# A hybrid decoder layer on 8 cores: HGRN values from score sums over x, weight landing places by page, products read bank by bank

### What does this kernel compute?

```python
D_MODEL, SEQ, MIX_WIDTH, D_FF = 1024, 512, 512, 4096   # 8 heads x 64 (SB), 4 heads x 128 (HGRN)
h = rms_norm(x, g0)
(rg_x, sb_q, sb_k, sb_v, hg_q, hg_f, hg_i, hg_g, gate_a, gate_b, gate_c) = split(h @ w_in)
y_a = rg_lru(causal_depthwise_conv(rg_x))              # block-diagonal gates, scan over time
# stick-breaking attention, strictly causal:
z = q @ k.T / 8;  log_keep = where(causal, log_sigmoid(-z), 0)
y_b = where(causal, exp(log_sigmoid(z) + suffix_sum(log_keep)), 0) @ v
# HGRN2, per head, b = running sum of log_f:
q = silu(hg_q); k = (1 - lb) * sigmoid(-hg_f); v = hg_i
o_t = sum over s <= t of (q_t * exp(b_t - b_s) * k_s).sum() * v_s
y_c = o * rsqrt(mean(o * o)) * norm_gain * silu(hg_g)
merged = sum_b sigmoid(gate_b) * (y_b @ w_branch[b])
x = x + rms_norm(merged @ w_out, g1)
x = x + rms_norm(square(relu(rms_norm(x, g2) @ w_up)) @ w_down, g3)
```

### What was edited?

1. The full projection of the HGRN input is gone. In its place: the scores of the core's 64 queries against all keys (`key_scores`, with the decayed keys `f_t` used as they are), their sums over x by tokens (`score_sums`, x loaded once more as tokens x channels, 2 MB), times the gain, and one product with the HGRN input weights (`value_tile`). The transposes of the keys, the state products, the output products and the transposes of the output that belonged to the old way go.
2. On-chip memory is one arena of 46 pages of 4 KB per partition; weights land in whatever page is free at that step of the order, also in those of the rounded h and weight halves during the last full projection.
3. Order: forget, RG (the own query tile of HGRN behind its first unit, the level chain begun inside RG), own tiles, all six gate tiles, score sums, value tile, then keys and, right behind them, values (in banks of their own), then branches 0, 2, 1.
4. The results of a full projection are read bank by bank as each is done. Own tiles are made as halves of 256 columns and turned by transposes; sigmoids and silus are made by tanh; the low halves are all made by DVE; the mean squares come from ACT over x by tokens; suffix sums are rounded products of high and low parts.
5. The cores take their token blocks in the order of `BLOCKS`.

The core of the diff:

```diff
+BLOCKS = (7, 0, 6, 1, 5, 2, 4, 3)
...
-PLAN = ([("full", 5, 4), ("own", 4, 4), ("full", 0, 4), ("gate", (0, 0), 4), ("full", 6, 4),
-         ("own", 1, 4), ("gate", (0, 1), 4), ("own", 7, 4), ("gate", (1, 0), 4), ("gate", (1, 1), 4),
-         ("full", 2, 4), ("full", 3, 4), ("gate", (2, 0), 4), ("gate", (2, 1), 4)]
-        + [("br", b, 4) for b in (2, 0, 1)]
-        + [("out", part, 4) for part in range(2)]
-        + [("up", i, 4) for i in range(8)] + [("dn", i, 4) for i in range(8)])
...
+PLAN = ([("full", 5, range(4)), ("full", 0, range(1)), ("own", 4, range(4)), ("full", 0, range(1, 4)),
+         ("own", 1, range(4)), ("own", 7, range(4))]
+        + [("gate", (b, part), range(4)) for b in range(3) for part in range(2)]
+        + [("val", 6, range(4)), ("full", 2, range(4)), ("full", 3, range(4))]
+        + [("br", b, range(4)) for b in (0, 2, 1)]
+        + [("out", part, range(4)) for part in range(2)]
+        + [("up", i, range(4)) for i in range(8)] + [("dn", i, range(4)) for i in range(8)])
...
+N_PAGES = 46
+PG_HHI, PG_HLO, PG_WHI, PG_WLO = 0, 4, 8, 12
+PG_XIN, PG_HGF, PG_RGXC, PG_HGB, PG_SBK, PG_SUMS, PG_SC = 16, 16, 16, 18, 18, 18, 19
+PG_XTOK, PG_FT, PG_GI, PG_SBV, PG_HID = 20, 24, 24, 24, 24
+PG_HGK, PG_STICK, PG_RGX, PG_RGU, PG_RGA, PG_RGW = 26, 26, 28, 30, 32, 34
+_LAST = STEP[-1] + 1
+OPEN = ([(p, -1, _LAST, None) for p in range(35, N_PAGES)]
+        + [(p, -1, STEP[FULL_UNITS[7]], None) for p in (28, 29)] + [(p, -1, STEP[U_GATE[0] + 3], None) for p in range(30, 34)]
+        + [(PG_HGB, STEP[U_SQ], STEP[U_K + 3], "b")]
+        + [(p, STEP[U_GATE[0]], STEP[U_K + 3], "kd") for p in (26, 27)]
+        + [(PG_RGW, STEP[U_GATE[4]], _LAST, "rgw")]
+        + [(p, STEP[U_I], _LAST, "xtok") for p in range(20, 24)]
+        + [(p, STEP[U_K + 1], _LAST, "ya") for p in (16, 17, 28, 29, 30, 31, 32, 33)]
+        + [(4 * i + u, STEP[U_V + u], _LAST, ("v", u)) for u in range(4) for i in range(4)]
+        + [(p, STEP[U_BR[2]], _LAST, "av") for p in (26, 27)])
...
+def gone(U):
+
+    if U not in FULL_INDEX:
+        return STEP[U]
+    if U >= U_V:
+        return STEP[U_K + U - U_V] + 3
+    return max(STEP[U_GATE[4]] if U >= U_K else 0, 2 * U + 12)
+
+
+def landing_places():
+
+    free = [[first, page, last, event, None] for page, first, last, event in OPEN]
+    uses, places = {}, []
     for U in range(NU):
-        if U in joins:
-            free = [(q, None) for q in range(*joins[U])]
-        place, before = free.pop(0) if free else held.pop(0)
-        uses[place] = uses.get(place, 0) + 1
-        held.append((place, U))
-        places.append((place, before, uses[place]))
+        place = min((f for f in free if gone(U) <= f[2]), key=lambda f: (f[0], f[1]))
+        _, page, _, event, before = place
+        place[0], place[3], place[4] = gone(U), None, U
+        uses[page] = uses.get(page, 0) + 1
+        places.append((page, before, event, uses[page]))
     return places
...
+            for b in range(4):
+                sp.dma_start(xtok[:, b], xs_in[:, b]).then_inc(xs_got[b], 16)
...
+            def read_full(dst, group):
+
                 for j in range(4):
-                    dst = {W_RG: rg_xp[:, j, 3:XPW], W_F: hg_f[:, j], W_SK: sb_k[:, j]}[what]
-                    mark(v.tensor_tensor(dst, pacc[:, j], rstd_row, ALU.mult), full_read)
...
+            read_full(rg_x, 1)
+            level_merge(1)
+            level_d(3)
+            dve.wait_ge(d_exp, 1)
+            mark(v.tensor_tensor(f_t[:, :, 0:PREV], f_t[:, :, 0:PREV], hg_k[:, :, 0:PREV], ALU.mult), kd_ready)
+            level_q(3)
+            level_merge(2)
+            level_d(4)
+            conv(0)
+            level_q(4)
+            level_merge(3)
+            level_d(5)
+            dve.wait_ge(g_tanh, 1)
+            mark(v.scalar_tensor_tensor(yc_tok[:], yc_tok[:], 1.0, pown[:, 0, 0:256], ALU.add, ALU.mult), g_ready)
...
+            def gsum_part(i):
+
+                bank = (pc, pside)[i % 2]
+                dve.wait_ge(gsum_done, i + 1)
+                mark(v.tensor_tensor(gsum[:, 2 * i:2 * i + 2], bank[:].rearrange("p (b n) -> p b n", b=2),
+                                     gain0[:, 2 * i:2 * i + 2].unsqueeze(2).to_broadcast((P, 2, 256)), ALU.mult), gsum_read)
...
+            def value_tile(bank):
+
+                for u in range(4):
+                    wait_unit(U_I + u)
+                    pe.wait_ge(gsum_read, u + 1)
+                    for kk in range(2):
+                        for j in range(2):
+                            for half in range(2):
+                                h = 2 * half + j
+                                last = mm(pown[OWN * half:OWN * half + OWN, bank, P * j:P * j + P],
+                                          gsum[:, 2 * u + kk, h * OWN:(h + 1) * OWN],
+                                          raw_tile(U_I + u)[:, 512 * kk + h * P:512 * kk + (h + 1) * P],
+                                          start=(u == 0 and kk == 0 and j == 0), stop=(u == 3 and kk == 1),
+                                          skip_group_check=True)
+                    last.then_inc(unit_used, 1)
...
+            def key_scores():
+
+                pe.wait_ge(kd_ready, 1)
+                pe.wait_ge(qb_ready, 1)
+                pe.wait_ge(q_copied, 3)
+                pe.wait_ge(lev_m, 7)
+                for b in range(4):
+                    bank = pc if b < 2 else pside
+                    n_keys = P if b < 3 else OWN
+                    for h in range(4):
+                        at_h = 256 * (b % 2) + h * OWN
+                        last = mm(bank[0:n_keys, at_h:at_h + OWN], f_t[:, h, b * P:b * P + n_keys],
+                                  qb[:, h * OWN:(h + 1) * OWN], start=(b % 2 == 0 and h == 0), stop=True,
+                                  skip_group_check=True)
+                last.then_inc(scores_done, 1)
+
+            def score_sums(i):
+
+                bank = (pc, pside)[i % 2]
+                if i == 0:
+                    pe.wait_ge(sc_dve, 1)
+                    pe.wait_ge(sc_act, 1)
+                    for b in range(4):
+                        pe.wait_ge(xs_got[b], 16)
+                elif i >= 2:
+                    pe.wait_ge(gsum_read, i - 1)
+                for dt in range(2):
+                    for b in range(4):
+                        k = 2 * i + dt
+                        last = mm(bank[:, 256 * dt:256 * dt + 256], xtok[:, b, k * P:(k + 1) * P], sc[:, b],
+                                  start=(dt == 0 and b == 0), stop=(b == 3), skip_group_check=True)
+                last.then_inc(gsum_done, 1)
+
             def att_suffix():
 
-                pe.wait_ge(sp_masked, 1)
-                for b in range(3, -1, -1):
-                    if b == 1:
-                        pe.wait_ge(sp_ready, 2)
-                    mm(pacc[:, b], ntri[:], stick[:, b], start=False, stop=(b == 3), skip_group_check=True)
-                mm(pacc[:, 2], nones[:], stick[:, 3], start=False, stop=True, skip_group_check=True)
-                pe.wait_ge(summed, 1)
-                mm(pacc[:, 1], nones[:], sum23, start=False, stop=True, skip_group_check=True)
-                mm(pacc[:, 0], nones[:], sum123, start=False, stop=True, skip_group_check=True).then_inc(suf_done, 1)
+                pe.wait_ge(tri_ready, 2)
+                pe.wait_ge(s_lo, 3)
+                for part, total in ((stick_hi, sums_hi), (stick_lo, sums_lo)):
+                    closes = part is stick_lo
+                    mm(pacc[:, 3], ntri[:], part[:, 3], start=False, stop=closes, skip_group_check=True)
+                    mm(pacc[:, 2], ntri[:], part[:, 2], start=False, stop=False, skip_group_check=True)
+                    mm(pacc[:, 2], nones[:], part[:, 3], start=False, stop=closes, skip_group_check=True)
+                    mm(pacc[:, 1], ntri[:], part[:, 1], start=False, stop=False, skip_group_check=True)
+                    mm(pacc[:, 1], nones[:], total[:, 0], start=False, stop=closes, skip_group_check=True)
+                    mm(pacc[:, 0], ntri[:], part[:, 0], start=False, stop=False, skip_group_check=True)
+                    last = mm(pacc[:, 0], nones[:], total[:, 1], start=False, stop=closes, skip_group_check=True)
+                last.then_inc(suf_done, 1)
+
...
+            for u in range(4):
+                full_unit(0, u, rstd_rows if u == 3 else None)
+            pe.wait_ge(h_lo, KT + 1)
+            full_unit(1, 0)
+            own_tile(0, U_HQ)
+            full_unit(1, 1, lambda: turn_q(0))
+            full_unit(1, 2)
+            level(0)
+            full_unit(1, 3)
+            level(1)
+            own_tile(1, U_SQ)
+            level(2)
+            pe.wait_ge(own_copied, 1)
+            own_tile(0, U_G, lambda: turn_q(1))
+            level(3)
+            pe.wait_ge(own_copied, 2)
+            gate_tile(0, 1, lambda: rg_products(0))
+            level(4)
+            gate_tile(1, 1, lambda: rg_products(1))
+            level(5)
```

(291 more changed lines are left out.)

1030 lines of the change are left out of this document (355 added, 675 removed).

### What did one profiled run look like?

How to read it: one execution, slowest core, us unless ns; L and a number is a source line. 1 busy time by engine, 2 the same in 40 slices (tenths; PEclk the granted TensorE clock), 3 DMA queues, 4 the chain that set the end, 5 groups by cost and what they waited for, 6 DMA issues and landing times.

```text
span 317.0 us, 3856 instructions; the slowest of 8 cores (310.3 to 317.0 us)
## 1 busy us (share of the span) xinstructions
PE 284.9 (90%) x1260; PEld 166.7 (53%) x1260; DVE 109.1 (34%) x150; ACT 118.2 (37%) x173; POOL 54.8 (17%) x65
## 2 busy tenths in 40 slices
PE   4999999974999979999999999998769999997663
PEld 4778678834777534677668866336223333331110
DVE  1596788268436583311021380511230000000002
ACT  3774499920100625362439735922011111100001
POOL 2237630305100320601324000410000000000000
PEclk9798898895899999999999999989997988999997
DMA  6999997039300599961994109999999999999971
GB/s 155 308 323 329 353 328 267 0 127 288 115 2 1 178 318 323 342 235 50 284 305 157 66 7 285 319 357 333 341 345 294 331 348 334 332 341 299 355 285 37
DMA packets 22052, 77.63 MB, mean 245 GB/s; under 512 B 2704, under 2 KB 2960, under 8 KB 22032
## 3 DMA queue, kind: packets, MB, share of 16 engines
q1 hardware_dynamic: 21888, 77.35, 74.7%
q10 hardware_dynamic: 144, 0.02, 0.1%
HBM read 77.10 MB, written 0.26 MB: 244 GB/s over the span
## 4 chain that ended last, share of the span: by engine, by line
PE 76%; DMA 7%; SPq 6%; DVE 5%; issue 3%; ACT 2%; POOL 1%; DVEq 0%; ACTq 0%; POOLq 0%
PE pown L1136 21%; PE pacc L1113 13%; PE pacc L1115 12%; PE pacc L1114 12%; SPq L362 6%; DMA arena<-in_wu 6%; PE pown L1126 4%; PE pown L1171 2%; DMA raw<-in_wu 2%; PE pside L1189 1%; PE pacc L1248 1%; PE pside L1261 1%; DVE lev_q L922 1%; PE pacc L1237 1%; PE pside L1208 1%
## 5 line engine op out<-in xcount | busy, mean ns | idle before, releaser
L1113 PE MATMUL pacc<-hhi,whi 128*128 128x512 f32 x96 | 42.7, 445 | 2.3 <-DVE wlo L825 2.1
L1115 PE MATMUL pacc<-hhi,wlo 128*128 128x512 f32 x96 | 39.7, 413 | 0.0
L1114 PE MATMUL pacc<-hlo,whi 128*128 128x512 f32 x96 | 39.3, 410 | 0.0
L398 POOL TENSOR_TENSOR wlo<-raw,whi 128x1024 fp32r<-128x1024 f32 x8 | 20.1, 2509 | 45.4 <-ACT whi L509 45.4
L1113 PE MATMUL pacc<-whi,hhi 128*128 128x512 f32 x64 | 26.4, 413 | 0.3 <-DVE arena L854 0.3
L1114 PE MATMUL pacc<-wlo,hhi 128*128 128x512 f32 x64 | 25.9, 405 | 0.0
L1115 PE MATMUL pacc<-whi,hlo 128*128 128x512 f32 x64 | 25.9, 404 | 0.0
L1077 DVE TENSOR_TENSOR arena<-pacc,gains 128x512 f32<-128x512 f32 x1 | 0.7, 692 | 68.8 <-ACT arena L782 68.8
L1113 PEld LDWEIGHTS pacc<-hhi,whi 128*128 128x128 f32 x96 | 19.4, 202 | 9.1 <-issue 5.4
L806 DVE TENSOR_TENSOR wlo<-raw,whi 128x1024 fp32r<-128x1024 f32 x9 | 11.9, 1318 | 30.4 <-ACT whi L509 30.4
L1114 PEld LDWEIGHTS pacc<-hlo,whi 128*128 128x128 f32 x96 | 19.5, 203 | 5.2 <-issue 1.4
(11 more groups left out here) (219 smaller groups left out, 409.8 us busy)
## 6 DMA issues: line engine op xcount, KB each, us to landing
raw<-in_wu SPq DMA_DIRECT2D x75, 512.0 KB, 11.9
arena<-in_wu SPq DMA_DIRECT2D x35, 512.0 KB, 18.6
late<-in_wu SPq DMA_DIRECT2D x28, 512.0 KB, 17.7
arena<-in_xt SPq DMA_DIRECT2D x3, 512.0 KB, 9.7
gains<-in_gains SPq DMA_DIRECT2D x1, 768.0 KB, 17.1
arena<-in_xt SPq DMA_DIRECT2D x2, 256.0 KB, 4.7
raw<-in_wu SPq DMA_DIRECT2D x2, 256.0 KB, 5.6
arena<-in_rgw SPq DMA_DIRECT2D x1, 512.0 KB, 19.4
```

The lines of the kernel that those rows point to most:

```text
L398: g.tensor_tensor(wlo[:, F % RING], raw_tile(FULL_UNITS[F]), whi[:, F % RING].bitcast(F32), ALU.subtract).then_inc(lo_pool, 1)
L1113: mm(pacc[:, j], left[0], right[0], start=(k == 0), stop=False)
L1114: mm(pacc[:, j], left[0], right[1], start=False, stop=False)
L1115: last = mm(pacc[:, j], left[1], right[0], start=False, stop=(k == KT - 1))
```

### What were the times without the change?

| | us |
|---|---|
| measured, median of 3 runs (lowest to highest) | 319.83 (319.21 to 328.97) |
| profiled execution, span of the slowest core | 317.0 (cores 310.3 to 317.0) |
| TensorE busy | 284.9 (90%) |
| VectorE / ScalarE / GpSimd busy | 109.1 / 118.2 / 54.8 |
| DMA | 77.63 MB, 245 GB/s over the span |
| chain that ended last | PE 76%, DMA 7%, SP queue 6%, DVE 5% |

### Did it help?

The kernel now needs 13.0% less time.

The changed kernel took 277.91 us (median), the kernel before 319.21 us in the same comparison: ratio 0.870, 95% interval 0.868 to 0.873, 41 us faster. Forecast were 297 us and a range of 287 to 308 us.

The account below looks back on a forecast made before the run. TensorE was taken to bound the kernel until the last full projection, the weights' transfers after it. 319.8 us less 17 before the up projection and 10 in the tail is 293, plus 4 for waits: 297 us, range 287 to 308.

Parts of the forecast that it names:

- the sum up to the start of the up projection: From kernel start to the up projection: work taken out, new products put in and idle saved make it start 17 us earlier.
- the 4 us that I added for new waits: Whole kernel: waits opened by the new order of DVE and ACT work add 4 us to the forecast time.
- The last stretch would be TensorE's: From the up projection on: transfers run ahead, TensorE sets the tail, 64 us instead of 74, so 10 us more saved.
- 22 us of projection against 21 us of new products: HGRN input: a 22 us full projection replaced by score sums 14 us, key scores 2 us, value tile about 5 us.
- The wait in the middle: TensorE at 60 to 100 us: of 6 us idle, perhaps 3 us are saved.
- The 2 MB of x by tokens are swallowed by the idle DMA of the middle: Extra load of x by tokens: its 6 us of transfer are swallowed by idle DMA in the middle.
- The other side: Weight queue, in order, stalls on pages as long as before, so the 6 us transfer simply adds: 326 us; slower had 0.02.

### Why was the prediction wrong?

The direction was right, and so were the two mechanisms: less TensorE work before the up projection, and weights that run ahead. The time was 19 us too high, and the range (287 to 308 us) missed the 277.9 us by 9. **The step that failed is the sum up to the start of the up projection:** I had it 17 us earlier, and it came 27 us earlier (237.79 to 210.65 us). With it failed the 4 us that I added for new waits.

**The main cause of the measured 41 us** is a pair that needs each other: TensorE reaches the up projection 27 us earlier, and the weights no longer hold up the end, because their transfers run on while keys and values are made. With 24 of the landing pages held back until the values were done (8 of them until the branches) and TensorE's new order left as it is, the changed kernel took 303.3 us instead of 277, and the end of its chain was again made of transfers of 18 to 20 us from issue to landing. But room alone is not enough: with all the pages, and 27.4 us of TensorE products without use put in before the keys, it took 303 us as well. As ratios to the kernel before, holding back the pages left 0.963, putting in that work 0.957, and the whole change is 0.870 (0.877 in one execution on a chip of the experiments). The two separate gains are 12 and 14 us; the other 13 to 15 us exist only when both are there. The first of the two is not exactly the room of before: when the values were done 69 units were left to land in that run, 75 in the kernel before and 53 in the changed one. And of the TensorE savings only the exchange of the projection's products for the score sums was run by itself; the rest of their split is read from traces.

Point by point:

- **The last stretch would be TensorE's: right, mis-sized.** I took 64 us from the start of the up projection to the last product (64 units at 0.9 us and 6 us of turns); it took 60.4 us. A unit took 0.878 us (eight in 7.02 us), 56.2 us for 64. The turns between them took 2.7 us, and the first four units 5.35 us where four take 3.5. That is 4 us of the miss. It was also a near thing: the last weights landed only 2.4 us before the last product ended.
- **22 us of projection against 21 us of new products: right in its terms.** The score sums took 14.0 us (forecast 14), the key scores 3.4 us (2), the value tile 3.6 us (5). When a projection's products were put in the place of the score sums alone, the kernel lost 6.5 us, their stretch 8.0 us. With the old key transposes, state and output products (9.0 us) against the key scores and the value tile (7.0 us), the exchange of the HGRN input projection for sums over x is worth about 10 of the 41 us.
- **The sum up to the up projection: failed.** It came 27 us earlier, not 17. My terms (22 and 12 and 4 and 3 out, 14 and 2 and 5 in) add up to 20, and I wrote 17: 3 us are a plain slip. I left out the attention output, which now makes only the blocks that are used, as products of 64 columns side by side: 4.33 us before, 1.86 after. The Trainium skill (TensorEngine Tiling (Array Packing), When to Use Tiling) has two column tiles where the stationary side has 64 columns; the trace agrees, as half the number of columns in each of twice as many products took 0.43 of the time. The remaining 4.6 us are small parts: by the starts of the products the four projections that stay took some 2 us less and the level products 1 us less, and TensorE's time not busy up to the start of the up projection fell by 3.6 us (19.7 to 16.1) where I had 3. The first two go with the granted clock, which from 10 to 90 us was 0.84 before and 0.91 after.
- **The wait in the middle: mis-sized.** I counted 3 us for the idle 6.15 us before the first level product. It cost more than its length: for 6 us after it the granted clock was at the lower of its two levels (1.2 GHz), with products starting every 0.43 us instead of every 0.23. After the change this wait is gone, but the new waits described below bring their own stretches at the lower clock (3.4 us with one of 2.08 us, 5.7 us after one of 3.46 us), so that little is gained from it. These are the rows of the kernel before (start us, us, engine, line):

```profile
75.37 1.08 PE L1189 MATMUL pside<-own_q,own_k 128*64 128x64 f32 x8 [6.15 <-POOL arena L461]
76.39 0.80 PE L1113 MATMUL pacc<-whi,hhi 128*128 128x512 f32 x1
76.98 0.63 PE L1114 MATMUL pacc<-wlo,hhi 128*128 128x512 f32 x1
77.41 0.63 PE L1115 MATMUL pacc<-whi,hlo 128*128 128x512 f32 x1
...
81.66 0.40 PE L1113 MATMUL pacc<-whi,hhi 128*128 128x512 f32 x1
81.89 0.40 PE L1114 MATMUL pacc<-wlo,hhi 128*128 128x512 f32 x1
```

  The Trainium skill (TensorE: Matmul & The Clock Gate, Wait — 56ns, not 53.3ns?) has 427 and 216 ns between starts of 512 columns at the two levels; the trace has 427 (ten starts from 76.98 to 81.25 us) and 230.
- **4 us added for new waits: failed.** Two waits did appear, at the start, of 2.08 and 3.46 us, but TensorE's idle time from 10 to 130 us still fell, from 8.2 to 5.5 us (20 - 19.85, 20 - 20, 40 - 33.85 and 40 - 38.09 in the windows before), so that nothing was to be added for waits as a whole.
- **"The 2 MB of x by tokens are swallowed by the idle DMA of the middle": failed.** They are sent ahead of the fifth unit, where the queue is full (share 0.99 at 10 to 30 us). A unit behind them lands 22.13 us after its issue and is used at 38.67 us; TensorE stands for 3.46 us and then starts at the lower clock. This is read from the trace, no run moved those 2 MB; and they could not simply come later, since ACT makes the mean squares from them at 23.6 to 29 us:

```profile
16.40 22.13 DMA arena<-in_wu
38.67 1.06 ACT whi L428
39.83 0.56 DVE wlo L683
40.97 0.70 DVE arena L734
41.80 0.77 PE pacc L1024
```

- **The other side, a queue that stalls on pages as long as before, 326 us: not met, but the right lever.** The pages decided 26 us; held back, they gave 303 us and not 326.

The misses: 4 us of the tail, 4 us of added waits, 3 us of arithmetic, 2.5 us of attention output, together 13.5 of 19 us. Of the other 5.5 us, 4.6 are the rest of the sum up to the up projection, and about 1 us is the start of the sum (319.8 us, where the comparable executions have a median of 318.4). Part of the 4.6 us lies in the profile that I built on: its core was granted 0.85 and 0.89 at 10 to 50 us, while in the same execution cores 0 and 2 were granted 1.00 there and had spans of 310.8 and 310.3 us against its 317.0. On another chip, with nothing but its token blocks in another order, the kernel before was granted 1.00 there and took 315.6 us, as did the unaltered one on that chip. How the 4.6 us split between that clock and the kernel itself stays open.

### What carries over to other kernels?

When two resources end a kernel close to each other, test a change to one by holding the other as it was: here each gain alone gave 12 to 14 us, both 41. With an in-order queue of weights, count the units still to land at the moment the last big on-chip tile dies. Here 53, 61 and 69 units gave 277, 291 and 303 us, 1.6 us a unit, which is the transfer of its 512 KB; the number of pages held back (24) would have misled. Releasing a tile piece by piece while it is being used up keeps the queue moving (13.6 us here). Before adding an early load, look whether the queue is full at that place, not whether it is idle on average. And after such a change see how close the other resource follows: here the last weights land 2.4 us before the last product ends.

### What was not expected of the hardware?

A stopped queue did not restart slowly, though a coarse window suggests it: with the pages held back the 20 us from 180 to 200 us average 232 GB/s, but no byte moves until 184 us, and from 185 to 200 us the rate is 303 GB/s, against 317 GB/s over the same time in the kernel whose queue never stopped. To the last landing it averages 320 GB/s, 1.64 us a unit.

A wait of TensorE of 6.15 us was followed by products at 0.43 us instead of 0.23 for about 6 us more, so that the wait cost nearly half as much again. In the changed kernel a wait of 3.46 us was followed by 5.7 us of such products, and one of 2.08 us, with 1.4 us of other work between, by 3.4 us of them.
